# All 128 u blocks and dots in the first expert pipeline, only mixes in the second, and one of three gate grids kept on chip

## What was changed

All 128 u blocks and all 128 dots move into `peer_front`, in 128 slots of one block each; all 128 blocks go through `early`, and `peer_experts` holds mixes and mix rows alone. The third grid stays in `yard` and is multiplied in from there, by an instruction of its own in each turn; two grids are stored, in 16 pieces of 512 KB each. The buffers of the second pipeline lie outside `yard`: what is loaded ahead (4 gates, 2 early tiles, 2 v blocks) in a shared `spare`, the rest in space that `peer_front` gives up. The rings: 3 u rows for dots (2 before), 12 v rows for mix rows (8), 6 v blocks (4), 4 gates and 4 early tiles (as before, but now every turn takes one of both). No mix row is fetched before the second pipeline begins. The picking of experts uses a smaller one-hot buffer in two halves.

```diff
-        self.hot = s.sb("hot", [P, HEADS, TOPK * TOPK], BF16)
+        self.hot = s.sb("hot", [P, HEADS // 2, TOPK * TOPK], BF16)
...
+KEPT = GRIDS - 1
+PIECES = 16
 PIECE = NKEYS // PIECES
...
 
-    RING = 2
...
 
-    RING = 8
...
-    RING_V, RING_G, RING_E = 4, 4, 4
+    AHEAD, RING_V, RING_G, RING_E = 2, 6, 4, 4
...
+    def widen(self, s):
+        self.v += [s.sb(f"v{i}", [P, D])[:] for i in range(self.AHEAD, self.RING_V)]
+        self.ge += [s.sb(f"ge{i}", [P, DENSE])[:] for i in range(self.AHEAD, self.RING_E)]
...
-    def load_early(self, sp, e):
-        if e >= self.RING_E:
-            sp.wait_ge(self.act_low, early_block(e - self.RING_E) + 1)
+    def load_early(self, sp, m):
+        if m >= self.RING_E:
+            sp.wait_ge(self.act_low, m - self.RING_E + 1)
...
-    GATES_FROM, GATES_OVER = (18, 44, 70), 16
-    CHOICES = ((1, 8), (8, 16), (33, 42), (59, 68))
+    CHOICES = ((1, 8), (8, 17), (40, 55), (78, 93))
...
     turn_after = [b for a, b in CHOICES[1:]]
...
-    store_from = [a + GATES_OVER for a in GATES_FROM]
-    dot_slots = Spread([(17, 34, 22), (44, 60, 22), (70, 86, 24), (86, 95, 20)])
+    store_from = [a + GATES_OVER for a in GATES_FROM[0:KEPT]]
+    dot_slots = Spread([(18, 40, 34), (42, 56, 4), (57, 78, 35), (80, 94, 4), (95, 116, 35), (116, 126, 16)])
+    WEIGHTS_AT = (112, 126)
...
+        wide = [spare[:, i * BANK:(i + 1) * BANK].rearrange("p (t n) -> p t n", n=NKEYS) for i in range(2 * SLOTS)]
+        first, second = wide[0:SLOTS], wide[SLOTS:2 * SLOTS]
...
             def _(sp):
-                for r in range(SETS + EARLY + blocks.RING):
+                for r in range(SETS + NKEYS):
...
+                sp.wait_ge(spread, GRIDS * BATCHES)
-                    sp.wait_ge(kept[b], 16 * (turns.RING_E // 2))
-                sp.wait_ge(turns.stored[1], 16 * GRIDS)
+                    sp.wait_ge(kept[b], 16)
+                for m in range(turns.AHEAD):
                     turns.load_early(sp, m)
-                for p in (2, 3):
-                    sp.wait_ge(turns.stored[p], 16 * GRIDS)
-                for m in range(turns.RING_V):
                     turns.load_values(sp, m)
 
...
-                for i in range(DOTS_EARLY + dots.RING):
+                for i in range(STEPS):
                     dots.fetch(pool, i)
-                for p in range(PIECES // 2, PIECES):
-                    pool.wait_ge(turns.stored[p], 16 * GRIDS)
-                for i in range(mixes.RING):
-                    mixes.fetch(pool, i)
...
-                for n in range(EARLY):
+                for n in range(NKEYS):
...
-                    for g in range(GRIDS):
+                    for g in range(KEPT):
+                    if n in WEIGHTS_AT:
+                        part = weight_parts[WEIGHTS_AT.index(n)]
+                        act.wait_ge(dots.dotted, part.stop)
+                        nc.scalar.activation(weight[:, part], hid_last[:, part], ACT.Gelu).then_inc(early_gelued, 1)
...
+                    if n - 1 in WEIGHTS_AT:
+                        part = weight_parts[WEIGHTS_AT.index(n - 1)]
+                        dve.wait_ge(early_gelued, WEIGHTS_AT.index(n - 1) + 1)
+                        nc.vector.tensor_tensor(weight[:, part], weight[:, part], gate[:, part], ALU.mult).then_inc(early_weighed, 1)
...
+    grid = yard.rearrange("p (n t) -> p n t", t=GRID)
+        turns.widen(s)
+        mixes = MixRows(nc, s, v_tab, ids, weight, acc[:, TT - 1, :])
...
-                for m in range(TURNS):
-                    if m % TURN == 0 and m // TURN + blocks.RING < LATE:
-                        blocks.load(sp, FIRST + m // TURN + blocks.RING)
-                    if m + turns.RING_G < TURNS:
-                        turns.load_gates(sp, m + turns.RING_G)
-                        turns.load_values(sp, m + turns.RING_V)
-                    ahead = m + turns.RING_E + 1
-                    if ahead < TURNS and not late(ahead):
-                        turns.load_early(sp, ahead - ahead // TURN)
+                for m in range(AHEAD, NKEYS + turns.RING_V):
+                    if turns.RING_G <= m < NKEYS:
+                        turns.load_gates(sp, m)
+                    if m < NKEYS:
+                        turns.load_early(sp, m)
+                        turns.load_values(sp, m)
 
...
             def _(pool):
-                for m in range(TURNS):
-                    i = DOTS_EARLY + dots.RING + m // 2
-                    if m % 2 == 0 and i < STEPS:
-                        dots.fetch(pool, i)
-                    if m + mixes.RING < STEPS:
-                        mixes.fetch(pool, m + mixes.RING)
+                for i in range(STEPS):
+                    mixes.fetch(pool, i)
...
-                for j in range(AHEAD):
-                    blocks.multiply(pe, FIRST + j, DENSE)
-                for m in range(TURNS):
-                    mix(m)
-                    j = m // TURN + AHEAD
-                    if m % TURN == TURN - 2 and j < LATE:
-                        blocks.multiply(pe, FIRST + j, DENSE)
...
-                    nc.scalar.activation(gel[j % 2], blocks.bank[(FIRST + j) % 2][:, 0:DENSE], ACT.Gelu).then_inc(blocks.taken, 1)
-                for m in range(TURNS):
-                    q = m // TURN
-                    if m + AHEAD < TURNS:
-                        split_v(m + AHEAD)
-                        high(m + AHEAD)
-                    if m % TURN == 0 and q + blocks.RING < LATE:
-                        blocks.split_high(act, FIRST + q + blocks.RING)
-                    if m % TURN == TURN - 1 and q + AHEAD < LATE:
-                        gelu(q + AHEAD)
-                    if m % (2 * DOT_GROUP) == 2 * DOT_GROUP - 1 and m // (2 * DOT_GROUP) < GROUPS:
-                        k = m // (2 * DOT_GROUP)
-                        act.wait_ge(dots.dotted, part(k).stop)
+                    nc.scalar.copy(act_h[m % 4][:], turns.ge[m % turns.RING_E]).then_inc(act_high, 1)
+                    if m == AHEAD - 1:
+                        nc.scalar.mul(acc[:, TT - 1, :], acc[:, TT - 1, :], ALPHA).then_inc(scaled, 1)
...
-                    flat = turns.g[m % turns.RING_G].rearrange("p s a n -> p (s a n)")
-                    nc.vector.tensor_tensor(held(m), held(m), flat, ALU.mult).then_inc(turns.gated, 1)
+                    ge = turns.ge[m % turns.RING_E]
+                    nc.vector.tensor_tensor(ge[:, 0:KEPT * GRID], ge[:, 0:KEPT * GRID],
+                                            turns.g[m % turns.RING_G].rearrange("p s a n -> p (s a n)"), ALU.mult)
+                    nc.vector.tensor_tensor(ge[:, KEPT * GRID:], ge[:, KEPT * GRID:], grid[:, m, :], ALU.mult).then_inc(turns.gated, 1)
...
-                    if m % TURN == 1 and q + blocks.RING < LATE:
-                        blocks.split_u_low(dve, FIRST + q + blocks.RING)
-                    i = DOTS_EARLY + m // 2
-                    if m % 2 == 0 and i < STEPS:
-                        dots.dot(dve, i)
-
...
-    gates = nc.dram_tensor("gates", [P, GRIDS, NKEYS, GRID], F32).ap()
-    early = nc.dram_tensor("early", [EARLY, P, DENSE], F32).ap()
+    gates = nc.dram_tensor("gates", [P, KEPT, NKEYS, GRID], F32).ap()
+    early = nc.dram_tensor("early", [NKEYS, P, DENSE], F32).ap()
```

More of the change, by code:

```diff
@@ L1621, in __init__ @@
         self.top, self.topi = s.sb("top", [P, HEADS, TOPK]), s.sb("topi", [P, HEADS, TOPK], U32)
-        self.parts = [s.sb(f"part{i}", [P, HEADS * TOPK], U32) for i in range(4)]
+        self.parts = [s.sb(f"part{i}", [P, HEADS * TOPK], U32) for i in range(3)]
         self.digit = [s.sb(f"digit{i}", [P, HEADS * TOPK], BF16) for i in range(2)]
-        self.hot = s.sb("hot", [P, HEADS, TOPK * TOPK], BF16)
+        self.hot = s.sb("hot", [P, HEADS // 2, TOPK * TOPK], BF16)
         self.steps16 = s.sb("steps16", [P, TOPK], BF16)
@@ L1702, in choose @@
         place = topi.rearrange("p h k -> p (h k)")
-        by16, by4, low2, mid2 = (m[:, picked] for m in self.parts)
+        by16, by4, mid2 = (m[:, picked] for m in self.parts)
         first, second = (m[:, picked] for m in self.digit)
@@ L1713, in choose @@
         for side, digit in enumerate((first, second)):
[L1714 to L1715 removed]
+            for part in halves:
+                n = part.stop - part.start
+                each, wide, to = [P, n, TOPK, TOPK], [P, n * TOPK, TOPK], slice(part.start * TOPK, part.stop * TOPK)
+                hot4 = self.hot[:, 0:n].rearrange("p h (a b) -> p h a b", a=TOPK)
+                hot3 = self.hot[:, 0:n].rearrange("p h (k a) -> p (h k) a", a=TOPK)
+                link(v.tensor_tensor(hot3, digit[:, to].unsqueeze(2).broadcast_to(wide),
+                                     self.steps16[:].unsqueeze(1).broadcast_to(wide), ALU.is_equal))
+                link(v.tensor_tensor(hot4, hot4, n4[:, part, side].unsqueeze(2).broadcast_to(each), ALU.mult))
+                link(v.tensor_reduce(self.picks[:, 1 + side, picked][:, to], hot3, axis=AX.X, op=ALU.add))
+                yield
```

(102 more changed lines are left out.)

91 lines of the change are left out of this document (25 added, 66 removed).

## The computation

```python
def peer(h, w_q, sub_keys, u_tab, v_tab):
    ...
    def block(xb):
        q = (xb @ w_q).reshape(tb, PEER_HEADS, 2, PEER_DHALF)
        sc = jnp.einsum('thpd,hpnd->thpn', q, sub_keys, preferred_element_type=jnp.float32)
        top_s, top_i = lax.top_k(sc, PEER_TOPK)
        ...
        gate = jax.nn.softmax(best_s, -1).reshape(tb, PEER_HEADS * PEER_TOPK)
        ids = ids.reshape(tb, PEER_HEADS * PEER_TOPK)
        hid = jnp.einsum('td,ted->te', xb, u_tab[ids], preferred_element_type=jnp.float32)
        act = (gate * jax.nn.gelu(hid, approximate=False)).astype(xb.dtype)
        return jnp.einsum('te,ted->td', act, v_tab[ids])
```

## The kernel as it stood

| what | before |
|---|---|
| time, median of 3 | 2432.47 us |
| profiled execution: its time, its span | 2427.49 us, 2425.7 us |
| PE, DVE, ACT, POOL busy | 86%, 63%, 33%, 22% |
| first pipeline, u blocks (start of the first to end of the last matmul) | about 714 to 1274 us |
| second pipeline, matmuls | about 1312 to 1996 us |
| DMA whole kernel | 486.53 MB, 201 GB/s |
| `yard` from `gates`, issue to landing, median | 14.5 us |
| `yard` from `v`, issue to landing, median | 14.9 us |

### One profiled run, no edit

One profiled execution on the slowest core, in us unless ns is written; L12 is line 12 of the kernel. 1 busy time (PEld: TensorE's weight loads), 2 busy tenths in 40 slices (PEclk: granted clock), 3 DMA queues, 4 the chain that ended last, 5 costly groups with the idle time before them and its releaser, 6 DMA issues. The chain is left out here.

```text
span 2425.7 us, 29755 instructions; the slowest of 8 cores (2409.0 to 2425.7 us)
## 1 busy us (share of the span) xinstructions
PE 2087.1 (86%) x10899; PEld 1774.4 (73%) x10899; DVE 1532.0 (63%) x3201; ACT 811.1 (33%) x1483; POOL 537.2 (22%) x412
## 2 busy tenths in 40 slices
PE   6998788877999998989853999999999994986775
PEld 5886588867888998989853887877788883465332
DVE  3541755544689887878633777777777764336854
ACT  2224233332223655747511333323333323310000
POOL 2431100022410211202222222222234201002450
PEclk9999899989999999999976999999999997975898
DMA  4330000012325788797887999999999947128996
GB/s 123 88 97 8 2 1 1 1 60 71 97 80 176 238 250 278 241 309 231 256 282 248 317 319 319 324 317 321 318 314 314 310 153 235 55 90 275 331 336 238
DMA packets 221440, 486.53 MB, mean 201 GB/s; under 512 B 18000, under 2 KB 140336, under 8 KB 209776
## 3 DMA queue, kind: packets, MB, share of 16 engines
q1 hardware_dynamic: 157648, 237.66, 31.4%
q0 software_dynamic: 46224, 201.87, 25.6%
q10 hardware_dynamic: 17424, 45.10, 5.5%
HBM read 438.17 MB, written 46.40 MB: 200 GB/s over the span
## 5 line engine op out<-in xcount | busy, mean ns | idle before, releaser
L1931 PE MATMUL p0h_block_ps<-p0h_hTh,p0h_block_h 128*128 128x384 f32 (+1 forms) x1152 | 408.8, 355 | 96.7 <-PEq L73 38.7
L1931 PE MATMUL p0h_block_ps<-p0h_hTl,p0h_block_h 128*128 128x384 f32 (+1 forms) x1152 | 400.2, 347 | 0.0
L1931 PE MATMUL p0h_block_ps<-p0h_hTh,p0h_block_l 128*128 128x384 f32 (+1 forms) x1152 | 399.6, 347 | 0.0
L1951 POOL DMA_INDIRECT p0h_u_rows<-in_u_dram,p0h_ids x128 | 135.7, 1060 | 797.4 <-DVE p0h_u_rows L1958 729.0
L1931 PEld LDWEIGHTS p0h_block_ps<-p0h_hTh,p0h_block_h 128*128 128x128 f32 x1152 | 222.8, 193 | 109.5 <-issue 61.6
L2400 DVE TENSOR_TENSOR p0e_vl<-p0h_yard,p0e_vh 128x1024 fp32r<-128x1024 f32 x128 | 156.6, 1223 | 159.1 <-ACT p0e_vh L2346 158.9
L2327 PE MATMUL p0e_ops<-p0e_vh,p0e_acth 128*128 128x512 f32 x768 | 240.0, 394 | 19.2 <-DVE p0e_actl L2396 18.9
L1909 ACT CAST p0h_block_h<-p0h_block 128x1024 fp32r<-128x1024 f32 x144 | 151.3, 1051 | 292.2 <-DMA p0h_block<-in_uT_dram 161.5
L2327 PE MATMUL p0e_ops<-p0e_vl,p0e_acth 128*128 128x512 f32 x768 | 237.6, 391 | 0.0
L2327 PE MATMUL p0e_ops<-p0e_vh,p0e_actl 128*128 128x512 f32 x768 | 237.6, 391 | 0.0
L2346 ACT CAST p0e_vh<-p0h_yard 128x1024 fp32r<-128x1024 f32 x128 | 134.4, 1050 | 287.9 <-DMA p0h_yard<-in_v_dram 159.8
(11 more groups left out here) (503 smaller groups left out, 3652.2 us busy)
## 6 DMA issues: line engine op xcount, KB each, us to landing
p0h_block<-in_uT_dram SPq DMA_DIRECT2D x128, 512.0 KB, 5.4
p0h_yard<-in_v_dram SPq DMA_DIRECT2D x128, 512.0 KB, 14.9
gates<-p0h_yard ACTq DMA_DIRECT2D x24, 1024.0 KB, 8.9
p0h_yard<-gates SPq DMA_DIRECT2D x128, 192.0 KB, 14.5
early<-p0f_gel ACTq DMA_DIRECT2D x96, 192.0 KB, 4.6
p0h_yard<-early SPq DMA_DIRECT2D x96, 192.0 KB, 14.2
gdnp_raw<-in_a_w_in_dram SPq DMA_DIRECT2D x16, 1024.0 KB, 6.4
p0h_block<-in_peer_w_q_dram SPq DMA_DIRECT2D x16, 512.0 KB, 4.3
```

The source lines that it names most:

```text
L1931: last = self.nc.tensor.matmul(self.bank[r % 2][:, 0:cols], w[:, k, :], x[:, k, 0:cols], start=(k == 0 and m == 0), stop=(k == KC - 1 and ...
L1951: self.nc.gpsimd.indirect_dma_start(self.rows[i % self.RING][:], None, self.u_tab, bass.IndirectOffsetOnAxis(ap=self.ids[:, i:i + 1], axis ...
```

## Measured

The edit saved 2.6% of the run time.

The kernel after takes 0.974 of the time before (95% interval 0.968 to 0.980), which leaves out runs in which one die ran at a lower clock; those lift the median of the four timed runs to 2414.91 us. The others took 2361.25, 2366.44 and 2372.68 us, those of before 2428.41 and 2432.47, so the time fell by some 64 us, 2.6%. On a second chip the same pair gave 0.971 (0.965 to 0.977).

What follows compares the result with a forecast made beforehand. The prediction took TensorE to bound the first pipeline's u blocks and DMA the second pipeline. Its terms, 108 - 9 - 107, gave about -8 us, and -17 with shorter store waits: 2415 us, range 2378 to 2445.

Steps and rivals of the forecast that it cites:

- the sum: Whole kernel: 108 - 9 - 107, about -8 us, and -17 us with shorter waits behind half-size stores.
- The second pipeline was bound by DMA and would lose 107 us: Second pipeline, about 684 us at DMA share 1.01: 212 MB falls to 176 MB, 555 us, taken as 577, 107 less.
- 22 us were added on top: Second pipeline: ramp, tail and imperfect queueing lift the 555 us of DMA time to 577 us.
- The loads are issued only about three turns ahead, which might stretch a turn to 4.9 us: Second pipeline, strongest way to slower: loads land after 14 us; at 4.9 us a turn it takes 627 us, the kernel 2465.
- The first pipeline would grow by 108 us, less 9 for shorter waits behind smaller stores: First pipeline, bound by TensorE: 636 us of work and some 32 us of waits, 668 us; half-size stores shorten further waits.
- 32 us of remaining waits: First pipeline: waits left beside 636 us of work for 128 blocks, making 668 us.
- The seam would shrink by 9 us, from 38.7 to 30: Between the pipelines: dots end earlier, but the second pipeline must split its first v block before multiplying; 30 us idle, 9 less.

## Afterwards

### Why the direction of the sum held and its size came out too small

The forecast was 2415 us, 17 less than before, with 2378 to 2445 as its range and a chance of 0.16 for more than 2% faster. The kernel took 2361 to 2373 us, runs with a die at a lower clock left out: 2.6% less, some 48 us under the forecast and below its range. That the median of the four timed runs is 2414.91 us is a coincidence and bears nothing out.

The main cause of the measured 54 us (profiled runs) is the cleared end of the first pipeline and the seam behind it, not the move of the u blocks as such. The move alone is a loss: the second pipeline became 112 us shorter, while 32 blocks of 24 matmuls at the 0.173 us by which they follow each other are 133 us of work for the first. That is +21 us. Against it stand 42 us that the first pipeline took less than its old 560 us and those 133 together (it took 651), and 32 us at the seam: 74 us, net 53. Of the 42 us, 26 are time in which TensorE stood still (28 us instead of 54), and 16 are shorter work, most of it regained clock. Of the 32 us, 20 were a wait for gathers of rows that the old kernel issued ahead for the second pipeline; the rest was mostly the wait for the last dots.

**The second pipeline was bound by DMA and would lose 107 us: right in mechanism, and 5 us short in size.** It lost 112 of 687.5 us (read as 684 in the forecast). From its first to its last matmul it moved 174.4 MB instead of 206.1, 31.7 less, at 303 GB/s instead of 300; at that rate 31.7 MB are 105 us. The forecast's terms were off in ways that cancelled: its own subtraction (212 less 17, 21 and 8, plus 6) gives 172 MB and not the 176 that it used, its rate of 317 GB/s was never the mean of the pipeline, and 22 us were added on top. That DMA bound it could not be read from busy times, TensorE being busy 668 of 687.5 us. It was shown by leaving 89 us of TensorE's work out of that pipeline: the kernel gained 16 us, and TensorE stood still for 75.6 us instead of 19.3. TensorE's work had to leave all the same: with 668 us of it the pipeline could not have ended in 576. Now it is near both limits: TensorE is busy 546 of 576 us, at 303 GB/s.

**The loads are issued only about three turns ahead, which might stretch a turn to 4.9 us: did not happen.** 128 turns took 575.5 us, 4.5 us each. The new waits are there but short: the multiply by the gates waited for early tiles 23.1 and 19.3 us in all, in 31 places of at most 4.4 us.

**The first pipeline would grow by 108 us, less 9 for shorter waits behind smaller stores: +91, right in mechanism and 8 us too much in size.** The forecast put 636 us of work and 32 of waits; from 711 to 1360 us TensorE was busy 623 us and idle 26. The work was over-counted: 0.182 us a matmul was busy time divided by count in a window where block and grid matmuls alternate, and each matmul's record (0.33 us) overlaps its neighbours of the other kind. Matmul after matmul they start 0.173 us apart, 4.16 us a block, not 4.36; with that, the grid matmuls of the same window come to 0.116 us and not 0.10, and the work to 621 us. The crowd at the end was real, and both its parts were shown. Taking the last 20 dots out of the old first pipeline shortened it by 29 us; putting 8 MB of stores back at the end of the new one lengthened it by 23. What the forecast did not price by itself there (it lay within its 32 us of remaining waits) is the clock: in the old crowd the granted clock was 0.77, between its levels of 1.2 and 2.4 GHz, after TensorE had waited again and again, and 171 matmuls took 0.248 us each instead of 0.173, about 13 us more. The Trainium skill, "TensorE: Matmul & The Clock Gate", Part 1, describes a gate that halves TensorE's clock when the engine has been idle and opens it after activity; the trace agrees, with a clock of 0.77 in the crowd and 0.98 in the stretch that took its place.

**The seam would shrink by 9 us, from 38.7 to 30: the step that failed.** It shrank by 32 us, to 6.5. The forecast took only the 19.1 us behind the last dots for a wait and left the rest as if a change of stage cost it; and it charged the split of the first v block for more than the 3 us it takes. A change of stage took 3.0 us in the kernel after. In the old kernel 23.4 us passed between the last Gelu and the next pipeline. GpSimd gathered 8 rows ahead for it, and could issue them only behind the last dot; the last one landed at 1307.2 us, and the next pipeline began at 1312.15, 4.9 us later. The last early store whose landing the trace gives (192 KB) was in DRAM by 1293.5 us, so it was not what held the barrier. With the whole prefetch, 6 MB of v blocks and rows, moved behind the seam, TensorE's gap fell to 22.0 us and the kernel gained 10 us; again the next pipeline began 4.9 us behind the last gather. The new kernel gathers no row ahead, and its last u row had landed before the last early store was issued (on both cores for which the trace gives it). The other part, the wait for the last dots, fell from 19.1 to 4.1 us, since 16 dots are now spread over the last ten slots. This step alone is 23 of the 36 us by which the sum of stretches was too small.

**Open.** Why the next pipeline begins 4 to 5 us behind the last gather, where in the kernel after it begins about 1 us behind the last store, no run shows. The run that moved the prefetch moved v blocks and gathered rows together, so what the v blocks add to the wait is not separated; that the gathers hold the barrier is read from the order of events in four kernels. In the kernel before with 20 dots moved behind the seam, the second pipeline took 720 us, but no unchanged kernel was profiled on that chip, and on another it took 695.9 where the first chip had 687.5. What 10.5 MB cost there is known only as 24 to 33 us. Nor was the share of the new gate split (one grid read from SBUF) tried by itself.

### What to carry to other kernels

Before pricing a gap between two stages, compare it with the cheapest such change in the same trace and look for the transfer whose landing the next stage follows at a fixed distance. It need not be one that the code waits for by name: here it was gathers issued ahead for the next stage, and moving them behind the barrier, with the other loads issued ahead, gained 10 us. Work moved from a stage bound by DMA to one bound by TensorE gains little by itself; look for where dots, stores and prefetches meet, because there TensorE waits and also loses clock. An engine busy 97% of a stage need not be what bounds it: taking 89 us of its work away gave back 16.

### What the runs showed of the hardware

- A lower granted clock costs beside the waits that cause it: 0.248 us a matmul at 0.77 against 0.173 at full clock.
- A stage change with gathers of GpSimd pending ended 4.0 to 5.1 us after the last of them had landed, on every core and in every kernel for which the trace gives the landing. With none pending, in the kernel after, it ended about 1.1 us behind the landing of the last store (1.9 us after its issue, on the cores where the trace gives it).
- The landing of a 192 KB transfer of the early tiles (96 stores and 96 loads) spreads over a factor of ten in the kernel before: 1.9, 11.3 and 20.3 us (least, median, most, where the trace gives it).
- The fastest run of the kernel before took 2428 us on one chip, 2443 on a second and 2458 on a third; the ratios measured on the first two, 0.974 and 0.971, agree far better than times across chips.
